# State-space products on all 128 rows, with layouts changed through DRAM, in a hybrid decoder layer on 8 cores

**Profile.** One profiled execution on the slowest core, in us unless ns is written; L12 is line 12 of the kernel. 1 busy time (PEld: TensorE's weight loads), 2 busy tenths in 40 slices (PEclk: granted clock), 3 DMA queues, 4 the chain that ended last, 5 costly groups with the idle time before them and its releaser, 6 DMA issues.

```text
span 814.4 us, 15417 instructions; the slowest of 8 cores (811.0 to 814.4 us)
## 1 busy us (share of the span) xinstructions
PE 720.8 (89%) x6169; PEld 369.1 (45%) x6240; DVE 494.6 (61%) x479; ACT 335.6 (41%) x427; POOL 216.4 (27%) x217
## 2 busy tenths in 40 slices
PE   0386499789988988999999999999999999999995
PEld 0246257346545553444444444444444444444442
DVE  4995745765765683677777777777777652222222
ACT  4748536426346143544544444454444411111111
POOL 7601100300330141244344544333333300001000
PEclk9997597989899899999999999999999999999999
DMA  8533911331230129225445363312211154233221
GB/s 259 191 71 48 235 74 46 127 101 60 105 131 4 53 84 188 74 38 94 76 68 89 52 99 58 53 27 43 36 29 24 44 197 155 104 104 104 80 94 40
DMA packets 23655, 72.39 MB, mean 89 GB/s; under 512 B 3888, under 2 KB 4528, under 8 KB 23552
## 3 DMA queue, kind: packets, MB, share of 16 engines
q1 hardware_dynamic: 15008, 51.31, 19.0%
q0 software_dynamic: 8576, 20.09, 15.5%
HBM read 73.78 MB, written 18.52 MB: 113 GB/s over the span
## 4 chain that ended last, share of the span: by engine, by line
PE 81%; DVE 6%; issue 5%; ACT 4%; POOL 2%; DMA 2%; DVEq 0%; ACTq 0%; POOLq 0%; SPq 0%
PE ps L646 38%; PE ps L682 20%; PE ps L556 5%; PE ps L461 4%; PE ps L516 3%; PE ps L550 2%; PE ps L476 2%; DMA sb_x<-x 1%; PE ps L623 1%; POOL sb_stae L1238 1%; PE ps L437 1%; POOL sb_rstd L1240 1%; ACT sb_hT L714 1%; DMA sb_s5p<-s5p 1%; PE ps L613 1%
## 5 line engine op out<-in xcount | busy, mean ns | idle before, releaser
L646 PE MATMUL ps<-sb_h,sb_w_up 128*128 128x512 bf16 x1372 | 311.1, 378 | 4.0 <-ACT sb_h L738 1.8
L875 ACT ACTIVATE sb_cvt<-ps,sb_vecs 128x1024 f32<-128x1024 f32 (+1 forms) x88 | 106.0, 1204 | 162.7 <-PE ps L648 87.3
L646 PEld LDWEIGHTS ps<-sb_h,sb_w_up 128*128 128x128 bf16 x1408 | 112.6, 97 | 126.7 <-issue 1.7
L1187 DVE SCALAR_TENSOR_TENSOR sb_cvt<-ps,sb_vecs,sb_cvt 128x1023 f32<-128x1023 f32 (+1 forms) x88 | 112.8, 1282 | 80.2 <-ACT sb_cvt L875 80.2
L1317 POOL TENSOR_TENSOR sb_actT<-sb_cvt 128x1024 bf16<-128x1024 f32 (+1 forms) x44 | 103.5, 2352 | 193.3 <-DVE sb_cvt L1189 185.0
L682 PE MATMUL ps<-sb_w_dn,sb_actT 128*128 128x512 bf16 x690 | 151.4, 379 | 0.8 <-issue 0.2
L1189 DVE SCALAR_TENSOR_TENSOR sb_cvt<-ps,sb_vecs,sb_cvt 128x1022 f32<-128x1022 f32 x88 | 112.8, 1282 | 9.2
L1238 POOL TENSOR_SCALAR sb_stae<-sb_stat 128x1 f32<-128x1 f32 (+1 forms) x51 | 26.9, 528 | 333.4 <-ACT sb_yo L899 143.1
L682 PEld LDWEIGHTS ps<-sb_w_dn,sb_actT 128*128 128x128 bf16 x704 | 68.7, 98 | 83.1 <-issue 0.4
L899 ACT ACTIVATE sb_yo<-sb_xd 128x1024 f32<-128x1024 f32 (+1 forms) x17 | 18.0, 1057 | 128.2 <-DVE sb_xd L1224 128.2
L461 PE MATMUL ps<-sb_w_out,sb_hT 128*128 128x512 bf16 x249 | 61.6, 409 | 6.4 <-DVE sb_x L1051 3.5
(11 more groups left out here) (217 smaller groups left out, 750.0 us busy)
## 6 DMA issues: line engine op xcount, KB each, us to landing
sb_x<-x SPq DMA_DIRECT2D x31, 512.0 KB, 6.1
sb_w_up<-w_up POOLq DMA_DIRECT2D x22, 512.0 KB, 7.0
x<-sb_x SPq DMA_DIRECT2D x16, 512.0 KB, 2.6
sb_xd<-x SPq DMA_DIRECT2D x16, 512.0 KB, 4.6
y<-sb_yo SPq DMA_DIRECT2D x16, 512.0 KB, 3.1
sb_w_dn<-w_down POOLq DMA_DIRECT2D x22, 256.0 KB, 8.3
sb_stg<-w_in SPq DMA_DIRECT2D x8, 512.0 KB, 14.6
sb_w_out<-w_out POOLq DMA_DIRECT2D x1, 2048.0 KB, 27.2
```

Source lines behind the costliest of these rows:

```text
L646: ins = e.matmul(o[:, i * 512:(i + 1) * 512], lhsT=w, rhs=h2[2 * u + i][:, k, 0:512], start=(k == 0), stop=(k == 7))
L875: e.activation(out=cvt[:, n % 2, gv, 0:1024 - c0], in_=bank(2 * (h % 3), 2)[:, c0:1024], func=AF.Identity, scale=cw(ch, 2), bias=cb(ch)).t ...
L1187: STT(out=c1, in0=p1, scalar=cw(ch, 1), in1=c1, op0=ALU.mult, op1=ALU.add).then_inc(o.up(s_v))
```

**Old kernel.**

| | before |
|---|---|
| median of 3 runs | 815.94 us (814.13 to 817.55) |
| the profiled execution: its own time, and its slowest core's span | 815.41 us, 814.4 us |
| spans of the 8 cores | 811.0 to 814.4 us |
| busy: TensorE, VectorE, ScalarE, GpSimd | 720.8, 494.6, 335.6, 216.4 us |
| `Bst` products of block 1, 2, 3 begin | 132.74, 199.76, 262.87 us |
| up-projection begins | 327.45 us |

**Task.**

```python
def _s5_mixer(u, h0_re, h0_im, a_re, a_im, log_dt, b_re, b_im, c_re, c_im, d_skip, w_glu):
    ...
    a_bar = jnp.exp(dt_a)
    b_bar = ((a_bar - 1.0) / a)[:, :, None] * b
    bu = jnp.einsum('gph,nlgh->nlgp', b_bar, uf.astype(jnp.complex64))
    a_seq = jnp.broadcast_to(a_bar, bu.shape)
    _, h = lax.associative_scan(_lin_rec_op, (a_seq, bu), axis=1)
    ...
    y = jnp.real(jnp.einsum('ghp,nlgp->nlgh', c, h)) + d_skip.astype(f32).reshape(S5_GROUPS, S5_CH) * uf
    y = jax.nn.gelu(y.reshape(n, l, D_S5), approximate=False)
    y = y * jax.nn.sigmoid(y @ w_glu.astype(f32))
    ...

def _layer(...):
    h = _rmsnorm(x, norm_mix_g)
    proj = h @ w_in
    u, v = proj[..., :D_S5], proj[..., D_S5:]
    y_s5, new_re, new_im = _s5_mixer(u, ...)
    y_pool, new_pool = _pool_mixer(v, ...)
    x = x + jnp.concatenate([y_s5, y_pool], axis=-1) @ w_out
    h = _rmsnorm(x, norm_ffn_g)
    y_ffn, new_conv = _conv_ffn(h, conv_buf, ffn_w_up, ffn_conv_w, ffn_conv_b, ffn_w_down)
    x = x + y_ffn
```

**Change tried.**

- The projected inputs leave PSUM ordered by step (`uJ`), go to DRAM (`um`) and come back as `u8`, with 16 channels by 8 steps of one group on the 128 rows. The products for the chunk states (`B8`), within the chunk (`T8m`, a block-Toeplitz matrix for each group, and `H8`, the skip term) and from the states (`C8`) each have all 8 steps in one product: 64 instructions of 64 columns in each of the three places and block.
- The output after GELU goes to DRAM (`ym`) and back (`yg`), channels on the rows, ordered by step. Tokens keep that order through the output projection, the loads and stores of x and the second norm, and are put back in order when the second norm's transposes leave PSUM.
- `T8m` is built at the start by 36 copies on the SP queue and one GpSimd pass.
- The gate projection of block b stands inside the in-projection of block b+2. VectorE takes the adds of the output projection after the whole scan and rotation instead of between their steps. The last block's gate and output projections stand between the first up-projection units, which use two pairs of PSUM banks at first.

```diff
--- before.py
+++ after.py
...
+    um_d = nc.dram_tensor("um", [NBLK, 128, 2048], BF16).ap()
+    ym_d = nc.dram_tensor("ym", [NBLK, 128, 2048], BF16).ap()
...
+    uJ = sb("uJ", [128, T8, 4, CH], BF16, o_)
+    yg8 = sb("yg8", [128, 2, NQ, CH], BF16, o_); o_ += 4096
...
+    T8s = sb("T8s", [128, T8, 2 * NQ, 16], BF16, o_ + 8192)
...
+    steps = lambda a, j: a.rearrange("(c j) d -> j c d", j=T8)[j]
...
-        def x2_load(b):
-            for t in range(4):
-                if b == 0:
-                    e.wait_ge(s_k0, 1)
-                else:
-                    e.wait_ge(s_xn2, 4 * (b - 1) + t + 1)
-                    e.wait_ge(s_x2st[t], 16 * b)
-                e.dma_start(out=x2[t][:], in_=x_d[b * BT + t * 128:b * BT + (t + 1) * 128, :]).then_inc(s_x2[t], 16)
-        def x2_store(b):
-            for t in range(4):
-                e.wait_ge(s_xadd, 4 * b + t + 1)
-                e.dma_start(out=x2_d[b * BT + t * 128:b * BT + (t + 1) * 128, :], in_=x2[t][:]).then_inc(s_x2st[t], 16)
+        def x2_load(b, t):
+            if b > 0:
+                e.wait_ge(s_xn2, 4 * (b - 1) + t + 1)
+                e.wait_ge(s_x2st[t], 32 * b)
+            for i in range(2):
+                e.dma_start(out=x2[t][64 * i:64 * i + 64, :], in_=steps(x_d[b * BT:(b + 1) * BT, :], 2 * t + i)).then_inc(s_x2[t], 16)
+        def x2_store(b, t):
+            e.wait_ge(s_xadd, 4 * b + t + 1)
+            for i in range(2):
+                e.dma_start(out=steps(x2_d[b * BT:(b + 1) * BT, :], 2 * t + i), in_=x2[t][64 * i:64 * i + 64, :]).then_inc(s_x2st[t], 16)
+        def u_out(b):
+            e.wait_ge(s_iev, 8 * b + 4)
+            e.dma_start(out=um_d[b], in_=uJ[:].rearrange("p j k c -> p (j k c)")).then_inc(s_um, 16)
+        def u_in(b):
+            e.wait_ge(s_um, 16 * (b + 1))
+            if b > 0:
+                e.wait_ge(s_y1, b)
+            src = um_d[b].rearrange("(x h) (j f) -> j h x f", x=8, j=T8)
+            for j in range(T8):
+                e.dma_start(out=u8[16 * j:16 * j + 16, :, :, :].rearrange("p x k c -> p x (k c)"), in_=src[j]).then_inc(s_u8, 16)
+        def y_out(b):
+            for qh in range(2):
+                for a in range(2):
+                    e.wait_ge(s_yg, 4 * b + 2 * qh + a + 1)
+                    e.dma_start(out=ym_d[b][:, a * 1024 + qh * 512:a * 1024 + qh * 512 + 512],
+                                in_=yg8[:, a, 8 * qh:8 * qh + 8, :].rearrange("p q c -> p (q c)")).then_inc(s_ym, 16)
+        def y_in(b):
+            e.wait_ge(s_ym, 64 * (b + 1))
+            if b == 0:
+                e.wait_ge(s_sq1, t1(last, 0))
+            else:
+                e.wait_ge(s_mix, 4 * b)
+            src = ym_d[b].rearrange("(j h) (a x f) -> x a h j f", j=T8, a=2, x=4)
+            for q4 in range(4):
+                for a in range(2):
+                    p0 = 32 * q4 + 16 * a
+                    e.dma_start(out=yg[p0:p0 + 16, :, :, :].rearrange("p j k c -> p j (k c)"), in_=src[q4, a]).then_inc(s_ygu, 16)
...
+        u_out(0)
+        u_in(0)
+        e.wait_ge(s_kev, 1)
+        e.wait_ge(s_kd, 1)
+        e.wait_ge(s_zero, 4)
+        for j in range(T8):
+            for n in range(T8 - j):
+                e.dma_start(out=T8s[16 * j:16 * j + 16, j + n, :, :], in_=KB[16 * (7 - n):16 * (7 - n) + 16, :, :, :].rearrange("p q a h -> p (q a) h")).then_inc(s_t8, 16)
...
+        y_out(0)
+        y_in(0)
...
         for b in range(1, NBLK):
-            for n in ((11, 12, 13), (16,), ())[b - 1]:
-                x1_load(n)
-            x2_store(b - 1)
-            for n in ((14, 15), (), ())[b - 1]:
-                x1_load(n)
-            x2_load(b)
+            if b < last:
+                u_out(b + 1)
...
+            if b < last:
+                u_in(b + 1)
+            for t in range(3):
+                x2_store(b - 1, t)
+            y_out(b)
+            x2_store(b - 1, 3)
+            y_in(b)
...
+        def in_proj(b, ms):
+            e.wait_ge(s_te1, t1(b, 3) + 1)
+            for m in ms:
+                take(("i", b, m))
+                for k in range(8):
+                    ins = e.matmul(rb(("i", b, m)), lhsT=w_in[:, k, m * 128:(m + 1) * 128], rhs=hT[:, k, :], start=(k == 0), stop=(k == 7))
+                ins.then_inc(s_i)
+        def chunk_states(b):
+            e.wait_ge(s_u8, 128 * (b + 1))
+            if b == 0:
+                e.wait_ge(s_bst, 4)
+            else:
+                e.wait_ge(s_yg, 4 * b)
+            for q in range(NQ):
+                q4, kc = q // 4, q % 4
+                for ri in range(2):
+                    for a in range(2):
+                        c0 = q4 * 512 + (kc * 2 + ri) * CH
+                        ins = e.matmul(PS[64 * a:64 * a + 64, c0:c0 + CH], lhsT=B8[:, q, ri, a, :], rhs=u8[:, 2 * q4 + a, kc, :],
+                                       start=True, stop=True, tile_position=(0, 64 * a))
+            ins.then_inc(s_l0)
+        y8 = lambda a, q: bank(2 * a + q // 8)[:, (q % 8) * CH:(q % 8 + 1) * CH]
+        def within_chunks(b):
+            e.wait_ge(s_in, b + 1)
+            if b == 0:
+                e.wait_ge(s_t8m, 1)
+                e.wait_ge(s_h8, 1)
+            for a in range(2):
+                for q in range(NQ):
+                    x, kc = 2 * (q // 4) + a, q % 4
+                    e.matmul(y8(a, q), lhsT=T8m[:, 2 * q + a, :, :], rhs=u8[:, x, kc, :], start=(q % 8 == 0), stop=False)
+                    ins = e.matmul(y8(a, q), lhsT=H8[:, x, kc, :], rhs=u8[:, x, kc, :], start=False, stop=False)
+            ins.then_inc(s_y1)
+        def from_states(b):
+            e.wait_ge(s_hb, 2 * b + 2)
+            if b == 0:
+                e.wait_ge(s_cc, 2)
+            for qh in range(2):
+                for q in range(8 * qh, 8 * qh + 8):
+                    for ri in range(2):
+                        for a in range(2):
+                            r = slice(64 * a, 64 * a + 64)
+                            ins = e.matmul(y8(a, q), lhsT=C8[r, ri, q, :, :], rhs=Hb[r, ri, q, 0:CH], start=False, stop=(q % 8 == 7 and ri == 1), tile_position=(64 * a, 0))
+                ins.then_inc(s_y2)
...
+        def gate_proj(b):
+            e.wait_ge(s_wglu, 16)
+            e.wait_ge(s_ygu, 128 * (b + 1))
+            for m in range(4):
+                take(("gl", b, m))
+                for k in range(4):
+                    ins = e.matmul(rb(("gl", b, m)), lhsT=w_glu[:, k, m * 128:(m + 1) * 128], rhs=yg[:, :, k, :], start=(k == 0), stop=(k == 3))
+                ins.then_inc(s_gl)
...
-        for n in range(T8):
-            e.wait_ge(s_g, 2)
-            if n < 2:
-                e.wait_ge(s_iev, 4)
-            else:
-                e.wait_ge(s_bst, n - 1)
-            o = bank(2 * (n % 2), 2)
-            for ri in range(2):
-                for q in range(NQ):
-                    q4, kc = q // 4, q % 4
-                    col = (kc * 2 + ri) * 128
-                    ins = e.matmul(o[32 * q4:32 * q4 + 32, col:col + 128], lhsT=Gnb[:, ri, n, q, :], rhs=identb[:],
-                                   start=True, stop=True, tile_position=(0, 32 * q4))
+        e.wait_ge(s_g, 2)
+        e.wait_ge(s_iev, 4)
+        for c in range(4):
+            if c >= 2:
+                e.wait_ge(s_bst, c - 1)
+            for q in range(4 * c, 4 * c + 4):
+                for ri in range(2):
+                    for a in range(2):
+                        r = slice(64 * a, 64 * a + 64)
+                        c0 = ((q % 4) * 2 + ri) * 64
+                        ins = e.matmul(bank(2 * (c % 2) + a)[:, c0:c0 + 64], lhsT=Gp[r, ri, q, :, :], rhs=identb[r, 64 * a:64 * a + 64],
+                                       start=True, stop=True, tile_position=(64 * a, 0))
             ins.then_inc(s_gtr)
         e.wait_ge(s_cz, 1)
         take(("k",), 2)
-        for n in range(T8):
-            for q in range(NQ):
-                q4, kc = q // 4, q % 4
-                o = rb2(("k",))[32 * q4:32 * q4 + 32, (n * 4 + kc) * 32:(n * 4 + kc + 1) * 32]
-                e.matmul(o, lhsT=Gnb[:, 0, n, q, :], rhs=Ccb[:, 0, q, :], start=True, stop=False, tile_position=(0, 32 * q4))
-                ins = e.matmul(o, lhsT=Gnb[:, 1, n, q, :], rhs=Ccb[:, 1, q, :], start=False, stop=True, tile_position=(0, 32 * q4))
...
         ins.then_inc(s_kmm)
...
-        for b in range(NBLK):
-            e.wait_ge(s_iev, 8 * b + 4)
-            if b == 0:
-                e.wait_ge(s_bst, T8)
-            else:
-                e.wait_ge(s_yg, 4 * b)
-            for ri in range(2):
-                for kc in range(4):
-                    for j in range(T8):
-                        for q4 in range(4):
-                            c0 = q4 * 512 + (kc * 2 + ri) * CH
-                            ins = e.matmul(PS[:, c0:c0 + CH], lhsT=Bst[32 * q4:32 * q4 + 32, kc, j, ri, :], rhs=uT[32 * q4:32 * q4 + 32, kc, j:BT:T8],
-                                           start=(j == 0), stop=(j == T8 - 1), tile_position=(32 * q4, 0))
```

(237 more changed lines are left out.)

703 lines of the change are left out of this document (363 added, 340 removed).

**Outcome.** The edit cost 7.6% of the run time.

| | before | after |
|---|---|---|
| median | 816.07 us | 879.09 us |
| ratio of the two, 95% interval | | 1.0758 (1.0723 to 1.0792) |
| the profiled execution: its own time, slowest core's span | 815.41, 814.4 us | 878.62, 877.6 us |
| TensorE instructions, busy | 6169 matmuls, 720.8 us | 4464 matmuls, 689.5 us |
| ScalarE busy | 335.6 us | 378.6 us |

The change makes the kernel 7.6% slower, 63 us; 758 us were forecast. One of the five executions of each kernel fell in a slower state of the chip (892.76 and 907.93 us); the ratio leaves these two out. Where the time came from, by the starts of each block's chunk-state products (line 580 now), of the first up-projection unit of the second half of the tokens, and of the down-projection (from the timelines).

The account below looks back on a forecast made before the run. TensorE was taken to set the pace before the up-projection, then VectorE's order at a 50 us period. Minus 20, 16, 13 and 11 us make minus 60, plus 2: minus 58, so 758 us, 80% range 736 to 786.

Parts of the forecast that it names:

- a saving of 16.6 us of TensorE's products in each block: Input, state and lag products, 22.2 us a block on TensorE, become 5.6 us of small products; nearly all on the path.
- 16, 13 and 11 us in blocks 1 to 3: Time expected off blocks 1, 2, and 3 with the passage to the up-projection, at a period of 50 us.
- another 20 us in block 0: Block 0, where TensorE is busy 47.1 of 66.7 us: fewer set-up products and earlier x loads give minus 20 us.
- its list of what is added: Copies through DRAM, mostly hidden, and at the start block-Toeplitz weights built by small copies and one GpSimd pass.
- The strongest way to slower: Output's DRAM way, queued behind other copies, delays the gate projection some 20 us every block: about 830 us; slower 0.04.
- The forecast of 1.9 us for 64 new products: In each of three places per block, 64 small products at 29 ns take 1.9 us, 5.6 us in all.
- The products from the states: Old TensorE products, as many as the 256 input products at 29 ns, so about 7.5 us a block, to be removed.
- The lag products: Old TensorE products to be removed, from 97.86 to 105.07 us in the trace, counted as 7.2 us a block.
- The forecast had block 1 start at 113 us: Start to block 1: 132.7 us before, less the 20 us term of block 0, gives 112.7 us.
- VectorE's busy 41 us plus 9 us as the period: With TensorE near 46 us a block, VectorE's 41 us in order and its waits come through: period of 50 us.
- forecast 80: Block 3 and passage: 89.2 us before, less 11 us, plus 2 us for first up-projection units with queued taps.

**Why the prediction was wrong.**

**What failed.** The prediction was 758 us, and the kernel took 879.09 us instead of 816.07. It had counted a saving of 16.6 us of TensorE's products in each block, had taken most of it as gain in time (16, 13 and 11 us in blocks 1 to 3, and another 20 us in block 0), and had put the new work on ScalarE at nothing without a reason: its list of what is added has the copies through DRAM and the building of the weights, and not the copy that puts the tokens back in order. That last term failed worst. Of the 121 us between forecast and measurement, the runs give 56 to it, 25 to the order of existing work on the SP queue, GpSimd and VectorE, and leave 40.

**The main cause: one copy that writes single two-byte elements 16 bytes apart.** The change keeps tokens ordered by step and puts them back in order when ScalarE copies the second norm's transposes out of PSUM. For each token tile, that instruction walks through 64 chunks with 8 bf16 elements between one write and the next. It took 4.95 us instead of 1.02 us, 16 times, and 12 of the 16 lie between the start of block 3 and the first up-projection unit on the second half of the tokens. With neighbouring columns written again (the token order not restored) and nothing else changed, the kernel took 822.68 us, 56 us less than the 879.09; the slowdown was 63. The scattered copy alone, put into the old kernel, made that 870.78 us from 816.23 us. The diff showed the pattern (`"p k (c j) -> p k j c"` on the output of an activation); the prediction has no word on it. In the profile of the kernel with the change TensorE waited 49.6 us in all for that copy. The strongest way to slower that the prediction named, waits on the output's way through DRAM of 20 us a block, was not the main cause: TensorE waited for those reads twice, 17.5 us in all.

**It is the order of writing.** Written two neighbours at a time, the same bytes in the same places took 1.10 us and the kernel 823.09 us, with tokens in order. The Trainium skill has a rule that fits, in the page "SBUF — State Buffer", section "Door 1: The DMA port swizzle", note on cachelines: SBUF has 16-byte lines, and full bandwidth needs at least two consecutive accesses to the same line. Single elements at 16 bytes never hit a line twice; pairs hit each twice. The trace agrees in both cases (4.95 and 1.10 us for 1024 elements). By the same note's other sentence, a stride of 8 bf16 would still be free, and the trace says it isn't: 4.8 times as long. That the line is the cause is not shown: no run wrote single two-byte elements at another spacing, so a cost of every such write by itself would fit these three times as well.

**The saving on TensorE was real, but smaller than counted.** The forecast of 1.9 us for 64 new products held: 1.9 us for the chunk states in blocks 0 and 1 and 1.20 us in blocks 2 and 3, 1.9 to 2.0 us within the chunk (where there are as many skip products besides, in the same time), 1.06 to 1.89 us from the states. Two terms of before were too large. The products from the states had been set at 7.5 us by the pitch of the input products, 29 ns; TensorE was busy with the 256 of them for 4.8 us in block 0 (19 ns each) and 4.0 to 4.4 us in the others. The lag products had been taken from block 0, 7.2 us, for every block; in blocks 2 and 3, at a granted clock of 0.95 and 0.92 and not 0.77, they kept TensorE busy 5.8 and 5.9 us (7.5 us in block 1). So the saving is 13 to 14 us a block, not 16.6.

**Where that saving went.** Without the scattered writes the kernel is at 823 us, still no faster than before, and 65 us above the forecast. Three moves of existing work, with nothing added or removed, gave 25 us of it back: a new order of the x loads (822.68 to 815.01 us, both with neighbouring columns), GpSimd's small duties ahead of its wait for the weights (then 805.26 us, with pairs written and the tokens in order; by themselves the pairs made 0.4 us of difference, in one run), and the window sums of the pooling ahead of the output projection's adds on VectorE (then 797.89 us). They name three takers:

- The start. A block-Toeplitz weight tile is built by 36 copies, issued one every 0.65 us, and a GpSimd pass behind them, which ended at 96 us. GpSimd's other small duties stood behind it in order, and ScalarE and then TensorE behind these; TensorE waited 17.8 us. With the sample's x loaded earlier, x of block 0 loaded later, and GpSimd's small duties ahead of the pass, the kernel took 805.26 us, against 815.01 us with the loads alone moved. The forecast had block 1 start at 113 us, and it started at 125.5 us even then.
- The way through DRAM of block 0's output, 19.0 us from the last GELU to the gate projection, because its write was issued behind 2 MB of x loads. With the loads behind it the gate projection started 9 us earlier, and block 1 took 55.5 us instead of 62.0.
- VectorE's order. Before, the adds of the output projection stood between the scan's steps; now VectorE does its whole chain, then follows TensorE's output projection tile by tile (idle 14.1 of 56.5 us in block 2, without the scattered writes), then norms and pooling, and only then starts the next chain, for which chunk states have waited 12 us. The forecast took VectorE's busy 41 us plus 9 us as the period; with the scattered writes gone it was 56.5 us in block 2. With the window sums of the pooling moved into that idle time, on top of the other moves, it was 52.0 us, and the kernel took 797.89 us against 805.26 without that move.

**What stays.** Even the kernel with pairs and all those moves is 40 us above the forecast. They lie ahead of block 1 (it starts at 126.1 us, forecast 113), in block 1 (56.9 us, forecast 51), a little in block 2 (52.0 us, forecast 50) and from the start of block 3 to the first up-projection unit on the second half (97.3 us, forecast 80). In this last stretch no in-projection is left to fill TensorE while VectorE's chain runs; TensorE waited 9.5 us for the output's way through DRAM, 4.2 us for the scaling of the gate and 5.8 us for the copies behind the second norm. Part of the 40 us may be the clock: in this kernel the granted clock was 0.94 on average, 0.96 before, and 0.89 in the last stretch, 0.94 before. The gate projection that followed the wait of 9.5 us ran at a granted clock of 0.60 and took 5.92 us; the one two blocks ahead of it, after a wait of 0.75 us, ran at 1.00 and took 3.61 us. How much of the 40 us is clock and how much order, no run here separates.

**What to carry to other kernels.**

Read every access pattern of a layout change, also those of the copies that only put the order back: walk the innermost step on the written side so that neighbours are written one after the other, and let the strided side be the read, which cost 0.07 us a copy here where the scattered write cost 3.9. When products get cheaper, first write down what each in-order engine does between two blocks; a saving on TensorE is worth only as much as the next engine's order lets through, and here moving existing instructions to earlier or idle places gave 25 us without any new work.

**What the runs showed of the hardware that was not expected.**

ScalarE's copies of PSUM to SBUF took 4.95 us for 1024 bf16 elements written 16 bytes apart, 1.03 us for neighbours and 1.10 us for pairs. Reading PSUM at a stride of 32 bytes, for the inputs ordered by step, cost nothing: 0.57 to 0.62 us for 512 fp32 elements, 0.59 to 0.62 us before.

While GpSimd copied the Toeplitz weights (3.62 us), a VectorE operation of the usual 1.23 us took 4.43 us, from the timeline of after:

```profile
92.06 3.62 POOL L1483 COPY sb_T8m<-sb_T8s 128x4096 bf16<-128x4096 bf16 x1 [19.39 <-DMA sb_T8s<-sb_KB]
...
92.33 4.43 DVE L1295 TENSOR_TENSOR sb_Hb<-sb_tC,sb_tD 128x1024 bf16<-128x1024 f32 x1
...
97.00 1.23 DVE L1298 TENSOR_TENSOR sb_tC<-sb_tB,sb_tabs 128x1024 f32<-128x1024 f32 x1
```

The two overlap for nearly the whole time of GpSimd's copy; that one holds up the other is inferred from this and from the kernel with the two queue moves, where a VectorE step on 128x16 elements, usually 0.18 us, took 3.58 us beside the same copy.
